# Decoder layer on eight cores: input arrays laid out by the host, mixer B's queries kept by residue of 16, two halves of dilation 16

### What is the reference?

```python
proj = h @ w_in                       # (8, 4096, 1024) @ (1024, 2304) -> qa ka va qb kb vb
oa = rms_norm(mixer_a(qa, ka, va, sinks_a), norm_a_g)   # window of 128 keys, 8 heads of 64, 2 kv heads
ob = rms_norm(mixer_b(qb, kb, vb), norm_b_g)            # 8 heads, patterns (128,1), (512,4), (2048,16)
mix = concat([oa, ob], -1) @ w_o
h = layer_norm(ALPHA * h + mix, ln1_g, ln1_b)
u = causal_dwconv(h @ w_up, conv_w, conv_b)             # w_up: (1024, 2*2816), 3 taps
gate, val = u[..., :2816], u[..., 2816:]
ff = (gelu(gate) * val) @ w_down
h = layer_norm(ALPHA * h + ff, ln2_g, ln2_b)
```

### Which lines change?

`xT`, `w_in`, `w_up` and `w_down` are laid out by the host so that each partition's part of a transfer lies in one piece, and `w_in`'s tile becomes three. `w_down` is loaded in 11 parts during the first tile's MLP. Mixer B's queries, its numerators and denominators in PSUM and `acc32` lie by residue of 16 within each tile of 512 tokens; the ALiBi tables of dilations 1 and 4 are put in that order, and the last multiplication of a tile puts the tokens back. The units of dilation 16 of each half of the sequence come just ahead of that half's four tiles. `tabA` is loaded before the second tile of `x`; `w_o` is loaded by GpSimd's queue through two buffers; the rows of the first tile are done earlier in pair 7, with `hb` (its cast to bfloat16) and its transposes spaced by three units; the first loads of `w_up` come at unit 32 of pair 7. Paddings in SBUF go.

```diff
-        return [(b, b, 256, 0, 4 * t, 0, 1), (b + 256, b + 256, 256, 256, 4 * t + 2, 256, 1)]
+        return [(b, b, 256, 0, 4 * t, 0), (b + 256, b + 256, 256, 256, 4 * t + 2, 256)]
     if r == 1:
-        out = [(b + 128, b + 128, 256, 128, 4 * t + 1, 128, 1), (b + 384, b + 384, 128, 384, 4 * t + 3, 384, 1)]
-        return [(b - 128, b, 128, 0, 4 * t - 1, 0, 1)] * (t > 0) + out
+        out = [(b + 128, b + 128, 256, 128, 4 * t + 1, 128), (b + 384, b + 384, 128, 384, 4 * t + 3, 384)]
+        return [(b - 128, b, 128, 0, 4 * t - 1, 0)] * (t > 0) + out
     if r == 16:
         b = 2048 * t
     span, per = 128 * r, (4 if r == 4 else 16)
     if t == 0:
         rhos = range(4 * c, 4 * c + 4)
-        return [(rho, rho, 128, 128 * i, rho, i if r == 4 else 128 * i, 4 if r == 4 else 1) for i, rho in enumerate(rhos)]
+        return [(rho, rho, 128, 128 * i, rho, i) for i, rho in enumerate(rhos)]
     out = []
     for i in range(2):
         rho = 4 * c + 2 * k + i
-        o0, ostep = (rho, 4) if r == 4 else (128 * (2 * k + i), 1)
-        out += [(b - span + rho, b + rho, 128, 256 * i, per * (t - 1) + rho, o0, ostep),
-                (b + rho, b + rho, 128, 256 * i + 128, per * t + rho, o0, ostep)]
+        out += [(b - span + rho, b + rho, 128, 256 * i, per * (t - 1) + rho, 2 * k + i),
+                (b + rho, b + rho, 128, 256 * i + 128, per * t + rho, 2 * k + i)]
     return out
+def kept_queries(row, r, at, n):
+    if r == 1:
+        tile = row[:, at // TT * TT:at // TT * TT + TT].rearrange("p (r b m) -> p b r m", r=16, m=8)
+        first = at % TT // 128
+        return tile[:, first:first + n // 128]
+    if r == 4:
+        return row[:, at // TT * TT:at // TT * TT + TT].rearrange("p (s r m) -> p r s m", s=4, r=4)[:, at % TT]
+    return row[:, at // 2048 * 2048:at // 2048 * 2048 + 2048].rearrange("p (t r m) -> p r t m", r=16, m=32)[:, at % 2048]
...
-        for t in range(NTT):
-            group(p, "b", t, 0, (1, 4))
+            for t in range(4 * n, 4 * n + 4):
+                group(p, "b", t, 0, (1, 4))
...
-              [(26 + i // 2, "sq", i) for i in range(4)] + [(29, "rms", 0)] + [(30 + i, "wo", i) for i in range(8)] +
-              [(32 + 2 * s, "ln1a", s) for s in range(4)] + [(33 + 2 * s, "ln1b", s) for s in range(4)] +
-              [(36 + 2 * s, "hb", s) for s in range(4)] + [(38 + 2 * s, "tr", s) for s in range(4)]]
+              [(12, "sq", 0), (13, "sq", 1), (14, "sq", 2), (17, "sq", 3), (18, "rms", 0)] +
+              [(19 + 3 * i // 2, "wo", i) for i in range(8)] + [(21 + 3 * s, "ln1a", s) for s in range(4)] +
+              [(22 + 3 * s, "ln1b", s) for s in range(4)] + [(28 + 3 * s, "hb", s) for s in range(4)] +
+              [(30 + 3 * s, "tr", s) for s in range(4)]]
...
-    xT = nc.dram_tensor("xT", [D, S], F32, kind="ExternalInput").ap()
-    w_in = nc.dram_tensor("w_in", [D, 2304], F32, kind="ExternalInput").ap()
+    xT = nc.dram_tensor("xT", [NTT, 128, 8, TT], F32, kind="ExternalInput").ap()
+    w_in = nc.dram_tensor("w_in", [128, 8 * 2304], F32, kind="ExternalInput").ap()
-    w_up = nc.dram_tensor("w_up", [D, 2 * DFF], F32, kind="ExternalInput").ap()
-    w_down = nc.dram_tensor("w_down", [DFF, D], F32, kind="ExternalInput").ap()
+    w_up = nc.dram_tensor("w_up", [128, NJ // 2, 8, 512], F32, kind="ExternalInput").ap()
+    w_down = nc.dram_tensor("w_down", [128, NJ, D], F32, kind="ExternalInput").ap()
...
-            w_in_bf = sb(ab, "w_in_bf", [128, 8, 1536], BF16)
+                wo32 = [sb(st, f"wo32_{i}", [128, D], F32) for i in range(2)]
+            w_val = sb(ab, "w_val", [128, 8, 512], BF16)
+            w_mid = sb(ab, "w_mid", [128, 8, 768], BF16)
+            w_end = sb(ab, "w_end", [128, 8, 256], BF16)
...
-            part = acc32[:, h, 2048 * n:2048 * n + 2048].rearrange("p (i r) -> p r i", r=16)
-            return part[:, 4 * c:4 * c + 4, :]
+            part = acc32[:, h, 2048 * n:2048 * n + 2048].rearrange("p (t r m) -> p r t m", r=16, m=32)
+            return part[:, 4 * c:4 * c + 4]
+        def by_residue(v):
+            return v.rearrange("p (m r) -> p r m", r=16)
...
-                    for ks, qs, nq, col0, _vb, _o0, _ostep in score_parts(r, t, c, k):
+                    for ks, qs, nq, col0, _vb, _o0 in score_parts(r, t, c, k):
                         for h in range(2):
                             rows = slice(h * 64, (h + 1) * 64)
                             if p < 4:
                                 kk, qq = kA[rows, ks:ks + 128], qA[rows, t % 2, p, qs - 512 * t:qs - 512 * t + nq]
                             else:
                                 kk = bqk[p % 2][rows, 1, ks:ks + r * 127 + 1:r]
-                                qq = bqk[p % 2][rows, 0, qs:qs + r * (nq - 1) + 1:r]
-                            mm = pe.matmul(pall[:, SLOT_BANK[("S", i)] + h, col0:col0 + nq], lhsT=kk, rhs=qq, start=True, stop=True)
+                                qq = kept_queries(bqk[p % 2][rows, 0, :], r, qs, nq)
+                            out = pall[:, SLOT_BANK[("S", i)] + h, col0:col0 + nq]
+                            mm = pe.matmul(out, lhsT=kk, rhs=qq, start=True, stop=True)
...
-                                mm = pe.matmul(pall[h * 64:h * 64 + 64, out_bank(g) + what, o0:o0 + ostep * (nq - 1) + 1:ostep],
-                                               lhsT=w, rhs=pt[i % NPT][:, h, col0:col0 + nq], start=i == first and n == 0,
+                                out = pall[h * 64:h * 64 + 64, out_bank(g) + what, :]
+                                prob = pt[i % NPT][:, h, col0:col0 + nq]
+                                if p < 4:
+                                    out = out[:, o0:o0 + nq]
+                                elif r == 16:
+                                    out = out[:, 128 * o0:128 * o0 + nq]
+                                else:
+                                    out = kept_queries(out, r, o0, nq)
+                                mm = pe.matmul(out, lhsT=w, rhs=prob, start=i == first and n == 0,
...
-                        dst = bqk[0][:, 0, t * TT:(t + 1) * TT]
+                        dst = bqk[0][:, 0, t * TT:(t + 1) * TT].rearrange("p (r m) -> p r m", r=16)
+                        src = by_residue(src)
...
-                    dve.tensor_copy(out=bqk[p % 2][:, i % 2, t * TT:(t + 1) * TT],
-                                    in_=pall[:, SLOT_BANK[("Q", i)], :]).then_inc(qk_done, 1)
+                    dst, src = bqk[p % 2][:, i % 2, t * TT:(t + 1) * TT], pall[:, SLOT_BANK[("Q", i)], :]
+                    if i % 2 == 0:
+                        dst, src = dst.rearrange("p (r m) -> p r m", r=16), by_residue(src)
+                    dve.tensor_copy(out=dst, in_=src).then_inc(qk_done, 1)
...
-                        if t == 0:
-                            dve.wait_ge(r16_act, 8 * (p - 4) + 8)
-                            dve.wait_ge(r16_dve, 8 * (p - 4) + 8)
+                        if t % 4 == 0:
+                            dve.wait_ge(r16_act, 8 * (p - 4) + t + 4)
+                            dve.wait_ge(r16_dve, 8 * (p - 4) + t + 4)
...
-                    dve.tensor_tensor(out=oT[n % 4][:], in0=src, in1=rec[n % 2][:], op=ALU.mult).then_inc(oT_done, 1)
+                    dst, by = oT[n % 4][:, :], rec[n % 2][:, :]
+                    if GROUPS[i][1] == "b":
+                        dst = dst.rearrange("p (m r) -> p m r", r=16)
+                        src = src.rearrange("p (r m) -> p m r", r=16)
+                        by = by.rearrange("p (r m) -> p m r", r=16)
+                    dve.tensor_tensor(out=dst, in0=src, in1=by, op=ALU.mult).then_inc(oT_done, 1)
...
-                pool.dma_start(out=xb[t % 2][:], in_=xT_v[:, :, t * TT:(t + 1) * TT]).then_inc(xb_in[t % 2], 16)
-            def load_w(k, lo, hi):
-                pool.dma_start(out=w_in_bf[:, :, lo:hi], in_=w_in_v[:, :, lo:hi]).then_inc(win_in[k], 16)
+                pool.dma_start(out=xb[t % 2][:], in_=xT[t]).then_inc(xb_in[t % 2], 16)
...
-            load_w(0, 0, 512)
-            load_w(1, 512, 1280)
-            load_w(2, 1280, 1536)
+            load_w(0, w_val, 0, 512)
+            load_w(1, w_mid, 512, 1280)
+            load_w(2, w_end, 1280, 1536)
+            pool.dma_start(out=tabA[:], in_=etab_d[:, 0:4, :]).then_inc(tabA_in, 16)
             load_x(1)
-            pool.dma_start(out=tabA[:], in_=etab_d[:, 0:4, :]).then_inc(tabA_in, 16)
...
+            def load_wo(kc):
+                if kc >= 2:
+                    pool.wait_ge(wo_scaled, kc - 1)
+                pool.dma_start(out=wo32[kc % 2][:], in_=w_o_v[:, kc, :]).then_inc(wo_in[kc % 2], 16)
+            pool.wait_ge(mask_done, NA)
+            for k in range(4):
+                pool.wait_ge(vst_out[k], 16 * NTT)
+            load_wo(0)
+            load_wo(1)
             pool.wait_ge(qk_mm, NQ)
             for kc in range(8):
-                pool.wait_ge(wo_in, 16 * (kc + 1))
```

(85 more changed lines are left out.)

11 lines of the change are left out of this document (4 added, 7 removed).

### Where does the old version spend its time?

The page is one execution under the profiler, slowest core; times in us unless marked ns, Lnnn a source line. Parts: engine busy times, 40 slices in busy tenths (PEclk is TensorE's granted clock), DMA queues, the critical chain, the costliest instruction groups (busy, mean ns, idle before and its releaser), DMA issues.

```text
span 1725.3 us, 33555 instructions; the slowest of 8 cores (1708.4 to 1725.3 us)
## 1 busy us (share of the span) xinstructions
PE 1609.0 (93%) x10873; PEld 795.6 (46%) x11056; DVE 1096.8 (64%) x1665; ACT 805.1 (47%) x1063; POOL 664.3 (39%) x971
## 2 busy tenths in 40 slices
PE   3899998989999967999999999999999999999996
PEld 1445454555545534444444444444444444444443
DVE  0344445665666767794794794794794794794773
ACT  0355556665666845551541541542542542542450
POOL 1000000000000225375475575575565565565534
PEclk9899999999999788999999999999999999999999
DMA  9567867877685442971531531541541541531421
GB/s 143 104 139 130 165 136 174 185 153 176 161 190 126 157 147 57 261 212 46 208 125 59 197 133 50 199 144 50 196 147 50 196 135 62 195 100 64 155 74 49
DMA packets 100107, 235.08 MB, mean 136 GB/s; under 512 B 22368, under 2 KB 70624, under 8 KB 84448
## 3 DMA queue, kind: packets, MB, share of 16 engines
q1 hardware_dynamic: 72448, 199.37, 34.9%
q0 software_dynamic: 27488, 33.56, 14.5%
HBM read 228.70 MB, written 49.28 MB: 161 GB/s over the span
## 4 chain that ended last, share of the span: by engine, by line
PE 77%; DMA 8%; issue 6%; DVE 4%; POOL 3%; ACT 2%; SPq 1%; DVEq 0%; ACTq 0%; POOLq 0%
PE pall L641 29%; PE pall L662 16%; PE pall L510 6%; PE pall L608 6%; PE pall L542 5%; PE pall L557 5%; PE pall L577 4%; DMA sb_tabA<-etab 3%; PE pall L537 3%; DMA sb_wo<-w_o 2%; POOL sb_xr L967 1%; DMA sb_xb<-x_d 1%; DVE sb_pt L871 1%; DMA sb_wu<-wup_d 1%; PE pall L532 1%
## 5 line engine op out<-in xcount | busy, mean ns | idle before, releaser
L641 PE MATMUL pall<-sb_hT,sb_wu 128*128 128x512 bf16 x2746 | 618.3, 380 | 8.5 <-DMA sb_wu<-wup_d 3.1
L641 PEld LDWEIGHTS pall<-sb_hT,sb_wu 128*128 128x128 bf16 x2816 | 274.7, 98 | 333.0 <-issue 7.2
L778 ACT ACTIVATE sb_ys<-pall,sb_cst 128x512 f32<-128x512 f32 x352 | 254.2, 773 | 305.5 <-PE pall L641 283.9
L718 ACT ACTIVATE sb_pt<-pall 128x1024 bf16<-128x1024 f32 (+1 forms) x236 | 238.4, 1016 | 189.6 <-PE pall L577 187.6
L662 PE MATMUL pall<-sb_wd,sb_gT 128*128 128x512 bf16 x1383 | 303.9, 379 | 1.4
L1033 POOL TENSOR_TENSOR sb_gT<-sb_ys 128x512 bf16<-128x512 f32 x176 | 191.9, 1091 | 128.6 <-ACT sb_ys L758 128.6
L662 PEld LDWEIGHTS pall<-sb_wd,sb_gT 128*128 128x128 bf16 x1408 | 136.6, 98 | 163.9 <-issue 2.8
L916 DVE SCALAR_TENSOR_TENSOR sb_ys<-pall,sb_cst,sb_ys 128x512 f32<-128x512 f32 x176 | 131.3, 746 | 79.4 <-ACT sb_ys L778 78.5
L758 ACT ACTIVATE sb_ys<-sb_ys 128x512 f32<-128x512 f32 x176 | 110.6, 629 | 128.5 <-POOL sb_ys L1045 126.7
L967 POOL TENSOR_TENSOR sb_xr<-sb_xr,sb_gb 128x1024 f32<-128x1024 f32 x64 | 151.3, 2363 | 43.5 <-DVE sb_xr L818 43.0
L608 PE MATMUL pall<-sb_pt,sb_ones 128*64 128x128 bf16 (+1 forms) x1488 | 163.4, 277 | 0.0
(11 more groups left out here) (75 smaller groups left out, 1524.0 us busy)
## 6 DMA issues: line engine op xcount, KB each, us to landing
sb_wu<-wup_d SPq DMA_DIRECT2D x88, 1024.0 KB, 5.0
sb_xb<-x_d SPq DMA_DIRECT2D x24, 1024.0 KB, 7.8
sb_xr<-x SPq DMA_DIRECT2D x32, 512.0 KB, 6.0
y<-sb_xr SPq DMA_DIRECT2D x31, 512.0 KB, 2.7
wup_d<-w_up POOLq DMA_DIRECT2D x11, 1024.0 KB, 22.2
sb_xb<-xT POOLq DMA_DIRECT2D x8, 1024.0 KB, 16.1
x_d<-sb_xb SPq DMA_DIRECT2D x8, 1024.0 KB, 5.5
accT_d<-sb_oT SPq DMA_DIRECT2D x64, 128.0 KB, 5.8
```

The source lines that it names most:

```text
L641: mm = pe.matmul(pall[:, pair_banks(u)[half], :], lhsT=wu[k % NWU][:, kc, off + half * 128:off + half * 128 + 128], rhs=hT[t % 2][:, kc, : ...
L718: act.activation(out=pt[i % NPT][:, :, lo:512], in_=pall[:, SLOT_BANK[("S", i)]:SLOT_BANK[("S", i)] + 2, lo:512], func=AF.Exp, scale=0.125 ...
L778: act.activation(out=ys[n % NY][:, half, 0:TT], in_=pall[:, pair_banks(PAIRS_T * t + i)[half], :], func=AF.Identity, scale=col(C_CW + cc * ...
```

### How fast was the old version?

| what | us |
|---|---|
| time, median of 3 | 1723.43 |
| the profiled execution: its own time, the span of the slowest core | 1725.3, 1725.3 |
| PE, DVE, ACT, POOL busy | 1609.0, 1096.8, 805.1, 664.3 |
| PE waits for the first part of `w_in`, once | 26.9 |
| longest wait of PE (a value matmul) for DVE's masked `pt` | 7.3 |
| start of the chain of waits: `tabA`'s load, from 6.6 us to its landing | 49.0 |
| pair 7, dilation 1 and 4, 560 to 600 us: PE busy, granted clock | 37.0, 0.74 |
| 600 to 620 us: PE busy, granted clock | 11.9, 0.88 |
| 645 to 665 us: PE busy, granted clock | 14.3, 0.91 |
| 665 to 700 us: PE busy, granted clock | 27.8, 0.80 |
| MLP, 780 to 1725 us: PE busy, granted clock | 924.6, 1.00 |
| `acc32`'s copy on DVE, each | 1.04 |

### What was expected?

The prediction took TensorE to bound mixer B, where the change acts. It summed 42 us (three pairs), 18 (last pair and what follows) and 8 (start) to 68 us saved, so 1656 us, range 1620 to 1700.

### Did it help?

Change in run time: -1.2%.

The changed kernel takes 1704.55 us (median of 4 runs) against 1723.51 us before: a ratio of 0.9879, with a 95% interval of 0.9857 to 0.99. That is about 21 us faster, where 67 us were forecast, and outside the range.

The account below looks back on a forecast made before the run.

Parts of the forecast that it names:

- How operands lie: Mixer B's matmuls: eight scores fall from 1.15 and 0.64 us to 0.35, dilation 4 values from 0.11 to 0.06.
- I count 14 us for each of three pairs: Mixer B's middle pairs: TensorE gets some 20 us less work per pair, of which 14 reach the end, 42 in all.
- masks, exponentials and transfers: Mixer B's pairs: VectorE and ScalarE at 68 of 90 us, mask waits and transfers keep some gain from the end.
- strongest way to slower: The rival: dilation 4 values load late, 10 us or more each, `w_down` arrives during first tile, half clock; 1735, chance slower 0.04.
- earlier rows: Last pair: the first tile's rows come earlier, one of the reduced waits within the 18 us term.
- The last pair and what follows gain ... 18 us: Last pair and after: gains more in waits than matmuls, from earlier rows, `w_o` there and sooner first `w_up`; 18 us.
- Larger packets: Loads at the start: whole rows may shorten the 26.9 us for `w_in`, part of the start's 8 us.
- The start: Kernel's start: the 7.3 us wait for `tabA`'s mask goes and whole rows may shorten `w_in`'s 26.9 us; 8 us.
- VectorE's side: Mixer B: strided reads in casts and last products cost VectorE time off the path; contiguous `acc32` copies pay for them.

### Why was the prediction wrong?

The forecast was 1656 us, from 42 us in three pairs of mixer B, 18 in the last pair and what follows, and 8 at the start. The kernel took 1704.55: on the slowest core the same stretches gave 16, -12 and 16. The net gain of 21 us comes from the queries' residue order and from the start, and it stayed small for two reasons: the first tile of the MLP became 18.6 us longer, and in a pair of mixer B only a quarter to a third of the matmul time that was saved reached the end.

**How operands lie: right.** The forecast said that eight score matmuls, 1.15 us with queries at a step of 16 and 0.64 at a step of 4, would take 0.35 us, and that value matmuls writing every fourth column would cost 0.06 instead of 0.11. They take 0.35 from start to start, and 0.05. It called the step between queries the only difference; the keys' steps differ too, but the changed kernel leaves the keys as they were and the cost is gone. With the tokens' order put back alone the scores take 1.15 us again and the kernel is as slow as before (ratio 1.001). So the rest of the change by itself gains nothing: what it brings at the start goes again in the first tile. The Trainium skill's page "SBUF — State Buffer", in the note in its section "Door 1: The DMA port swizzle", says that SBUF has lines of 16 bytes and needs two accesses in a line for full bandwidth, and that PSUM's lines have 8 bytes, so that matmuls slow down where their access to it is not contiguous. The trace agrees for a step of 16, one query in a line, and for the writes to every fourth column. At a step of 4 two queries lie in a line, and by that rule it would cost nothing; measured are 0.64 us instead of 0.35, and the measurement decides.

**"I count 14 us for each of three pairs": the first step that failed.** The pairs gave 5.3 us each on the slowest core, 3.7 by the medians of the eight cores. The forecast took a stretch of 110 us with 99 busy for a pair; a pair was 94.6 us long, with 87.6 busy in 94. TensorE's busy time fell by 13 us in it (by 16 a pair in the medians of the cores), less than the 20 that the sum of the matmuls promised. In part that is because eight score matmuls are busy for 0.42 or 0.46 us though the next start after 0.35; the rest was not traced. Most of the saving came back as idle time: 6.4 to 16.4 us in a pair, and 12.2 to 47.4 in three by the medians. The forecast named masks, exponentials and transfers as what would keep some of the gain from the end, but took 6 of 20 us for them without a row for that share. A unit is a chain, scores, exponential, mask, values, of which only two are under way, and PE's waits for masks rose from 5.2 to 18.2 us over three pairs. Nor is that chain the only limit. With the values three units behind instead of two, those waits fell to 0.2 us, waits for `x` and for values from DRAM rose from 6.9 to 22.2 us, and the time did not move (ratio 0.9868 against 0.9879). What a pair can reach with both mended was not tried, so which of them holds a pair stays open.

**The new order of the units costs instead of giving.** The forecast named late values of dilation 4 as its strongest way to slower: they came late, but by 5.4 us in three pairs, not by 10 us each. With all of dilation 16 first again, and the first tile's rows at their old places, the kernel was faster than the changed one (0.9835 against 0.9879, intervals that just touch), and the median core took 255.6 us for the three pairs instead of 264.7. So the halves cost 3 us a pair: without them the pairs gave 20 us of the 42 forecast. The part of the last pair's gain that was put down to earlier rows is not theirs: 7.1 us came there with the change, and 10.4 without that order and with the rows late.

**"The last pair and what follows gain ... 18 us": the step that failed most, by 30 us.** The last pair gained 7.1 us, and the first tile of the MLP lost 18.6 (135.1 to 153.8 us; 133.6 to 150.1 by the medians). Of the 48 us that are missing, 30 are missing here and 26 in the three pairs, and the start gave 8 more than forecast; the tile's loss is the largest single cause. Two waits of TensorE for loads make it. The first, 10.6 us, is for the last of the eleven parts in which the change loads `w_down`: each part is issued only after a step of the first tile, the last at 745.0 us, 5 us after the last up matmul. All eight cores have it (10.5 to 11.7 us), none had it before, and it was gone with `w_down` in two pieces ahead of the MLP. In the 20 us around it the granted clock was 0.66. The second, 7.8 us where 3.1 us were waited before, is for the second tile's attention outputs, which land 14.7 us after their issue. With these ahead of `w_up`'s third group it became one of 6.6 us for that group on the slowest core, and 1.9 us or less on the others; the kernel's time stayed the same within the intervals (ratios 0.9864 and 0.9879). On the three cores of the changed kernel that have the first wait alone, the tile took 144.4 to 147.4 us; no run was without both. The forecast had `w_down`'s late arrival only in half a sentence of its rival and gave it no term in the sum.

**Larger packets: counted as a gain only.** The host's layout of `w_down` makes each partition's part one long run. Loaded in two pieces it then moves in 288 packets of 20 KB instead of 2848 of 2 KB, and transfers of the other queue wait behind it. In the kernel before, the layouts alone made the first tile 29.7 us longer and the kernel 1.35% slower, with 28.7 us of waits for `w_up` where there were 3.1. In the changed kernel with `w_down` in two pieces, the layout alone made 170.4 us of 148.7. The Trainium skill's page "DMA: Bandwidth & Descriptors", section "Queues, rings and completion order", says that a DMA engine takes turns between queues only at packet boundaries and first drains a whole packet. This trace agrees: the attention outputs landed after 44.3 us behind packets of 20 KB, after 23.1 behind packets of 2 KB. The changed kernel itself pays little of this price: in eleven parts the packets hold 3.6 KB (1584 of them), and with the outputs ahead of `w_up`'s third group, as in the kernel before, the two landed after 8.8 and 15.0 us, where the kernel before has 7.9 and 13.8. With `w_down` in its old layout and in two pieces the kernel is not measurably faster than the changed one (0.9863 against 0.9879), as the outputs then come late behind `w_up`'s third group and `w_down`: one wait of 13.8 us in place of the two of 10.6 and 7.8.

**The start: right in kind, 8 us forecast and 15.8 measured.** Whole rows shortened the wait for `w_in` from 26.9 to 21.4 us, and the wait of 7.3 us for the first mask became 0.9. The layouts alone, with `tabA` still behind the second tile, gave 7.8 us.

**VectorE's side: right in its sizes.** The last products with strided reads rose from 0.69 to 1.15 us each, 3.7 us in a pair, the copies into `acc32` fell from 1.04 to 0.68, and VectorE's busy time in a middle pair hardly changed (60.0 and 61.2 us). That all of it is off the path, as the forecast had it, no run shows. Nor was `w_o` on GpSimd's queue or the earlier load of `w_up` undone alone.

### What carries over to other kernels?

Work taken off the busiest engine comes off the end only up to the next wait: before counting it, look how many units are under way and how full the transfers are. Here 13 to 16 us of matmul time in a pair brought 4 to 5. Laying an input out in one piece for each partition made its own load faster (with the layouts alone, the casts of `w_up` landed after 17.1 us instead of 22.2, in the median), and held up the transfers of another queue beside it where the packets became large: read the packets' mean size, and the landing times of the others, before and after. A load cut into parts must have its last part issued a landing time ahead of its use: here 4.9 to 10.3 us, and it was issued 5 us after TensorE was ready for it. And compare a stage on all cores: what the new order of the units cost in three pairs was 6 us on the slowest ones, where two runs of the same code differ by 4, and 9 us by the medians.

### What was not expected of the hardware?

- A weight load of 11.5 MB (float32) in packets of 20 KB instead of 2 KB landed sooner itself (34.2 instead of 53.3 us, median of its two pieces) but held a transfer of 1 MB on another queue for 44.3 us instead of 23.1.
- A matmul's moving operand at a step of 16 bf16 costs more than one at a step of 4 (1.15 and 0.64 us for eight of 128 columns), and with runs of 32 the eight took 0.42 to 0.46, the next instruction starting after 0.35.
- ScalarE's copy of 512 float32 out of PSUM to places 64 bytes apart took 1.07 us, to runs of 32 elements 0.60.
- In 33 us without a matmul the mean granted clock was 0.52, that is, close to the lower level of 1.2 GHz; in the changed kernel the 20 us around the wait of 10.6 us show 0.66, a mean of both levels.
